# Attention scores two pairs ahead instead of one, and ScalarE's exponentials ahead of its copies, in a decode-step kernel

## Chip, cores and metric

One Trainium2 chip (trn2), one of its cores. The metric is device time in microseconds (us) of one launch of the whole kernel; less is better.

## The reference, cut to what matters

One layer of a hybrid model is computed for a prompt of 1024 tokens and for eight short samples: an input projection, an mLSTM group, a sparse-attention group, gates, an output projection and a norm, all in fp32. The change is in the prompt's attention. There each block of 128 queries (a tile) attends in three ways: to compressed keys, to selected blocks of keys (with 1024 tokens all blocks are selected, so this is plain causal attention) and to a window of 512.

```python
s_c = jnp.einsum('bqhgd,bnhd->bqhgn', q, kv_c[:, :, 0]) * scale
p_c = masked_softmax(s_c, ...)
o_c = jnp.einsum('bqhgn,bnhd->bqhgd', p_c, kv_c[:, :, 1])
...
s_s = jnp.einsum('bqhgd,bqhsd->bqhgs', q_rot, ks) * scale
p_s = masked_softmax(s_s, ...)
o_s = jnp.einsum('bqhgs,bqhsd->bqhgd', p_s, vs)
...
s_w = jnp.einsum('bqhgd,bshd->bqhgs', q_rot, kv_win[:, :, 0]) * scale
p_w = masked_softmax(s_w, mask_w)
o_w = jnp.einsum('bqhgs,bshd->bqhgd', p_w, kv_win[:, :, 1])
return gates[..., 0:1] * o_c + gates[..., 1:2] * o_s + gates[..., 2:3] * o_w
```

## The kernel before

The kernel runs in stages: projections with the mLSTM steps woven in (until about 580 us), the prompt's attention (to about 810 us), the samples, and the output projection. Every engine has its own instruction list, written out by hand; engines meet only at semaphores, and each works its list strictly in the order written.

**The attention stage.** There are eight query tiles i, and eight pairs per tile: two branches (selected, window) times four heads g of a group. `pair(p)` (L572) gives for the running number p the tile, branch, g, first key block k0 and number of key blocks nb. A pair stands for two heads h = 0, 1 (one per key-value group), worked side by side. nb is i+1 in the selected branch and at most 5 in the window branch, so pairs 0 to 31 (tiles 0 to 3) have nb = 1, 2, 3, 4, and all later pairs five or more.

For each pair the work goes round four engines:

- **TensorE**, `scores(p)` (L2181): matmuls of queries and keys (L2196) and the causal mask added by a small matmul (L2202), into a score bank of PSUM. It raises `s_done`.
- **VectorE**, `max_of(p, h)` (L1613, instruction L1616): the negated row maximum. It raises `s_max`.
- **ScalarE**, `exps(p, h)` (L1169, instruction L1176 and its accumulator read): the exponential and its sum, into the weights buffer `pp[p % 2]`. It raises `s_exp`.
- **VectorE**, `scale(p, h)` (L1619): the reciprocal of the sum (L1625) and the scaling by it and by the gate (L1627). It raises `p_scaled`.
- **TensorE**, `turn_weights(p, h)` (L2205, instruction L2215): transposes of the weights, one per key block, into PSUM banks 4 and 5 in turn.
- **ScalarE**, `take_turned(p, h)` (L1179, instruction L1189): the copy of the transposed weights to SBUF (`VV` or `MT`).
- **TensorE**, `values(q, half)` (L2218, instruction L2228): weights times values for two pairs together, a step later, summed in bank 6.

**Score banks.** `score_bank` (L578) gives each h two banks; with nb up to 4 the pairs alternate between them by p % 2, with nb of 5 or more one pair takes both. So with nb up to 4 the scores of pair p+2 need the bank of pair p, and `scores` waits on `s_exp` for it (L2194); with nb over 4 it waits for the exponential of the pair before (L2191). The statistics `nmax` and `sums` have four places, u % 4 with u = 2p + h.

**Woven in** are, once per tile, parts of the next tile's compressed branch. On TensorE `aux(i+1, part)` stands at the end of pairs 0, 1, 3 and 5 of a tile: transposes of the queries (L2090), compressed scores (L2097, L2099), transposes of rotated queries (L2106), transposes of the compressed weights (L2112). On ScalarE `aux_act` (L1124) stands after pairs 0, 2, 3 and 5: copy of the queries (L1127), exponential of the compressed scores (L1130), copy of rotated queries (L1133), copy of the transposed weights (L1139). On VectorE `shift_compressed` (L1557 to L1559) stands in pair 1, `sum_compressed` (L1569 to L1573) in pair 2, `take_outputs` of the tile before (L1634) in pair 1. GpSimd rotates queries (L882 to L885) and scales the compressed weights (L923). In pair 2 TensorE also starts bank 6 with the compressed output (L2249). SyncE meanwhile loads pages for the samples (L721); its third such load waits for the scores of tile 0 (`s_done`, L758).

The three lists of the loop, cut to what sets the order. TensorE, in pair p:

```python
scores(p + 1)
turn_weights(p, 0)
...
values(p // 2 - 1, p % 2)
turn_weights(p, 1)
```

ScalarE has copy of (p, 0), exponentials of p+1, copy of (p, 1); VectorE has both maxima of p+1 and then both scalings of p+1. In the profile `XT` holds most of the attention's buffers (weights, statistics, queries), `PS` is PSUM, `KTR` the transposed keys, `KVN` the values, `cst` holds the identity matrix.

Of the kernel before, what the change touches and what calls it, by code (L numbers as in the profile page):

```python
# [19 lines left out]
NT = T // P  # L20
# [5 lines left out]
NH, ND, KVH = 8, 64, 2  # L26
# [150 lines left out]
def build(nc, I, O):  # L177
    ctx = ExitStack()
    with ctx:
# [353 lines left out]
        PAIRS = 8  # L533
# [38 lines left out]
        def pair(p):  # L572

            i, br, g = p // PAIRS, p // GQ % 2, p % GQ
            k0 = max(0, i - WB) if br else 0
            return i, br, g, k0, i + 1 - k0

        def score_bank(p, h):  # L578

            return 2 * h + (p % 2 if pair(p)[4] <= 4 else 0)  # L580

        turn_count, turns = [], 0
        for p in range(NT * PAIRS):
# [383 lines left out]
        def _(act):  # L967
# [69 lines left out]
            for u in range(8):  # L1037
                n = first_tile(u // 4) + 3 * (u % 4)
# [18 lines left out]
            for i in range(NT):  # L1057
                n = first_tile(3) + i
# [4 lines left out]
            for i in range(NT):  # L1063
                n = first_tile(4) + i
# [77 lines left out]
            for r in range(TILES[8]):  # L1142
                n = first_tile(8) + r
# [25 lines left out]
            def exps(p, h):  # L1169

                nb, u = pair(p)[4], 2 * p + h
                act.wait_ge(s_max, u + 1)
                if p >= 2:

                    act.wait_ge(p_turned, turn_count[u - 3])
                nc.scalar.activation(pp[p % 2][h][:, 0:nb * P], bank(score_bank(p, h), -(-nb // 4))[:, 0:nb * P], ACT.Exp,  # L1176
                                     bias=nmax[:, u % 4:u % 4 + 1], accum_out=sums[:, u % 4:u % 4 + 1]).then_inc(s_exp, 1)

            def take_turned(p, h):  # L1179

                i, br, g, k0, nb = pair(p)
                q = p // 2
                if q >= 2:

                    act.wait_ge(pv_done, q - 1)
                for j in range(0, nb, 4):
                    n, y = min(4, nb - j), turn_count[2 * p + h] + j // 4
                    act.wait_ge(p_turned, y + 1)
                    nc.scalar.activation(pt[q % 2][:, h, j:j + n, g % 2 * P:(g % 2 + 1) * P],  # L1189
                                         bank(4 + y % 2)[:, 0:n * P].rearrange("p (k t) -> p k t", k=n), ACT.Copy)\  # L1190
                        .then_inc(pt_ready, 1)
# [3 lines left out]
            aux_act(0, 3)  # L1195
            for p in range(NT * PAIRS):
                i = p // PAIRS
                take_turned(p, 0)
                if p + 1 < NT * PAIRS:
                    for h in range(KVH):  # L1200
                        exps(p + 1, h)
                take_turned(p, 1)
                if i + 1 < NT and p % PAIRS in ACT_AUX:
                    aux_act(i + 1, ACT_AUX.index(p % PAIRS))
# [129 lines left out]
        def _(dve):  # L1334
# [102 lines left out]
            for i in range(NT):  # L1437
                n = first_tile(2) + i
# [3 lines left out]
            for i in range(NT):  # L1442
                n = first_tile(4) + i
# [132 lines left out]
            for r in range(TILES[8]):  # L1576
                n = first_tile(8) + r
# [35 lines left out]
            def max_of(p, h):  # L1613
                nb, u = pair(p)[4], 2 * p + h
                dve.wait_ge(s_done, u + 1)
                nc.vector.tensor_reduce(nmax[:, u % 4:u % 4 + 1], bank(score_bank(p, h), -(-nb // 4))[:, 0:nb * P], AX.X, ALU.max,  # L1616
                                        negate=True).then_inc(s_max, 1)
# [16 lines left out]
                nc.vector.tensor_tensor(kt[:, :, tt], bank(6).rearrange("p (g t) -> p g t", g=GQ), gnt[:, :, tt],  # L1634
                                        ALU.mult).then_inc(on_ready, 1)

            for h in range(KVH):
                max_of(0, h)
            for h in range(KVH):
                scale(0, h)  # L1640
            for p in range(NT * PAIRS):
                i = p // PAIRS
                if p + 1 < NT * PAIRS:
                    for h in range(KVH):
                        max_of(p + 1, h)
                    if p % PAIRS == 1 and i:
                        take_outputs(i - 1)
                    for h in range(KVH):
                        scale(p + 1, h)
                if i + 1 < NT and p % PAIRS == SHIFT:  # L1650
                    shift_compressed(i + 1)
                if i + 1 < NT and p % PAIRS == SUM:
                    sum_compressed(i + 1)
# [279 lines left out]
        def _(pe):  # L1933
# [150 lines left out]
            def aux(i, part):  # L2084

                if part == 0:
                    if i:
                        pe.wait_ge(ptc_ready, i)
                    for g in range(GQ):
                        ins = nc.tensor.transpose(bank(aux_bank(i, part))[:, g * P:(g + 1) * P], qn[:, i, g * P:(g + 1) * P], ident)  # L2090
                    ins.then_inc(q_turned, 1)
                elif part == 1:
                    pe.wait_ge(qraw_ready, i + 1)
                    pe.wait_ge(masks_ready, 1)
                    for g in range(GQ):
                        b = bank(aux_bank(i, part))[:, g * P:(g + 1) * P]
                        mm(b, qraw_of(i)[:, g * P:(g + 1) * P], kc_bd, start=True, stop=False)  # L2097
                        mask = masks[:, K_CMP + i * NCMP:K_CMP + (i + 1) * NCMP].unsqueeze(1).broadcast_to([P, KVH, NCMP])
                        ins = mm(b.rearrange("p (h n) -> p h n", h=KVH), idb, mask, start=False, stop=True)  # L2099
                    ins.then_inc(sc_done, 1)  # L2100
                elif part == 2:
                    pe.wait_ge(q_rot, i + 1)
                    if i:
                        pe.wait_ge(sc_read, i + 1)
                    for g in range(GQ):
                        ins = nc.tensor.transpose(bank(aux_bank(i, part))[:, g * P:(g + 1) * P], qn[:, i, g * P:(g + 1) * P], ident)  # L2106
                    ins.then_inc(qr_turned, 1)
                else:
                    pe.wait_ge(pc_scaled, i + 1)
                    pe.wait_ge(qz_ready, i + 1)  # L2110
                    for g in range(GQ):
                        ins = nc.tensor.transpose(bank(aux_bank(i, part))[:, g * P:(g + 1) * P], pc[:, g * P:(g + 1) * P], ident)  # L2112
                    ins.then_inc(pct_turned, 1)

            for g, (name, c0, width) in enumerate(GROUPS):
# [11 lines left out]
                for r in range(TILES[g]):  # L2127
                    n = first_tile(g) + r
# [107 lines left out]
            pe.wait_ge(evac_act, evacuated(ALL - 1, "act"))  # L2236
            pe.wait_ge(evac_dve, evacuated(ALL - 1, "dve"))
            aux(0, 3)
            for p in range(NT * PAIRS):
                i = p // PAIRS  # L2240
                if p + 1 < NT * PAIRS:
                    scores(p + 1)
                turn_weights(p, 0)
                if p % PAIRS == 2:

                    pe.wait_ge(ptc_ready, i + 1)
                    if i:
                        pe.wait_ge(on_ready, i)
                    mm(bank(6), vc_bd, ptc, start=True, stop=False, skip_group_check=True).then_inc(oc_done, 1)  # L2249
                if p >= 2:  # L2250
                    values(p // 2 - 1, p % 2)
                turn_weights(p, 1)
                if i + 1 < NT and p % PAIRS in AUX:
                    aux(i + 1, AUX.index(p % PAIRS))
# [276 lines left out]
```

## Time and profile before

| what | us |
|---|---|
| median of 3 runs | 1086.29 |
| lowest and highest of them | 1084.59, 1086.70 |
| profiled execution, its time | 1080.76 |
| profiled execution, its span (first to last instruction) | 1079.0 |

The profile records one execution: for each engine which instruction ran when, from which source line, and what ended the idle time before it. "x4" behind a row means that so many like instructions stand together in it. Records of matmuls overlap, since they are pipelined. TensorE's clock was granted at 0.996 of full speed on average.

### The profile page before, as it was taken

Reading aid. Unit: us, or ns where it says so; the run is one execution under the profiler, and the core shown is the slowest. Engines: PE = TensorE matmul, PEld = TensorE weight load, DVE = VectorE, ACT = ScalarE, POOL = GpSimd, SP = SyncE. Lnnn points to the kernel's source line nnn. Section 1 sums busy time; section 2 is a strip of 40 time slices with the busy share of each in tenths; the row PEclk is TensorE's granted clock in tenths of the full one; section 3 lists DMA queues with packets and bytes.
Section 4 is the critical chain, followed back from the end, with each engine's and each line's share of the span. In section 5 each row is a group of like instructions: output and inputs, shape, how many; then the busy total and the mean of one; then the engine's idle time right before and its main releaser. Section 6 shows DMA issues by size and latency. Waiting matters only on the chain.

```text
span 1079.0 us, 14564 instructions
## 1 busy us (share of the span) xinstructions
PE 1036.1 (96%) x5353; PEld 620.3 (57%) x5353; DVE 473.4 (44%) x1041; ACT 335.4 (31%) x816; POOL 68.0 (6%) x173
## 2 busy tenths in 40 slices
PE   4999999999999999999999999999999899999997
PEld 3556664444445555578675555666656688445443
DVE  5454333100112222232345888777766466453542
ACT  5421110000001111111104677667766542122121
POOL 1000000000000001112001010100200410000000
PEclk9999999999999999999999999999999999999999
DMA  9402001030402124163101300000020658533512
GB/s 320 180 2 77 1 7 72 0 100 1 81 0 92 28 40 97 35 122 67 55 1 46 106 7 2 1 2 1 2 79 2 155 168 237 176 118 106 168 47 77
DMA packets 83917, 77.49 MB, mean 72 GB/s; under 512 B 29362, under 2 KB 68446, under 8 KB 83782
## 3 DMA queue, kind: packets, MB, share of 16 engines
q1 hardware_dynamic: 72470, 61.84, 19.0%
q10 hardware_dynamic: 11376, 14.72, 5.4%
q8 instruction: 43, 0.70, 0.3%
q14 instruction: 28, 0.23, 0.1%
HBM read 66.59 MB, written 14.10 MB: 75 GB/s over the span
## 4 chain that ended last, share of the span: by engine, by line
PE 86%; DVE 6%; DMA 2%; ACT 2%; issue 2%; SPq 1%; ACTq 0%; DVEq 0%
PE PS L2140 28%; PE PS L2133 14%; PE PS L2382 9%; PE PS L2196 7%; PE PS L2215 6%; PE PS L2228 6%; PE PS L2069 2%; PE PS L2202 1%; DMA WR<-in_w_out 1%; PE PS L2055 1%; PE PS L2411 1%; DMA out_s_C<-GM 1%; SPq L728 1%; PE PS L2138 1%; PE PS L2097 1%
## 5 line engine op out<-in xcount | busy, mean ns | idle before, releaser
L2140 PE MATMUL PS<-WR,XT 128*128 128x512 f32 (+1 forms) x768 | 306.9, 558 | 0.0
L2140 PEld LDWEIGHTS PS<-WR,XT 128*128 128x128 f32 x768 | 144.4, 191 | 147.3 <-issue 144.2
L2133 PE MATMUL PS<-XT,WR 128*128 128x352 f32 x576 | 173.0, 460 | 2.1 <-ACT QN L1046 2.1
L2133 PEld LDWEIGHTS PS<-XT,WR 128*128 128x128 f32 x576 | 108.7, 191 | 61.0 <-ACT QN L1046 2.6
L1616 DVE TENSOR_REDUCE XT<-PS 128x1 f32<-128x640 f32 (+7 forms) x128 | 84.4, 701 | 27.2 <-PE PS L2202 26.7
L2196 PE MATMUL PS<-KTR,XT 64*128 64x512 f32 (+3 forms) x352 | 79.1, 508 | 0.4 <-ACT XT L1176 0.2
L1176 ACT ACTIVATE XT<-PS,XT 128x640 f32<-128x640 f32 (+7 forms) x96 | 66.7, 701 | 9.0 <-DVE XT L1616 8.8
L2215 PE MATMUL PS<-cst,XT 128*128 128x128 f32 x396 | 61.9, 280 | 4.3 <-DVE XT L1627 3.2
L2382 PE MATMUL PS<-WR,KT 128*128 128x512 f32 x128 | 61.0, 599 | 1.6 <-DMA WR<-in_w_out 1.6
L2382 PE MATMUL PS<-WR,QT 128*128 128x512 f32 x128 | 61.2, 599 | 0.0
L1627 DVE TENSOR_SCALAR XT<-XT,small 128x640 f32<-128x640 f32 (+7 forms) x96 | 53.8, 560 | 3.5
L1189 ACT ACTIVATE MT<-PS 128x512 f32<-128x512 f32 (+3 forms) x96 | 41.1, 466 | 40.6 <-PE PS L2215 40.4
L2215 PEld LDWEIGHTS PS<-cst,XT 128*128 128x128 f32 x396 | 42.4, 141 | 18.3 <-issue 12.3
L2196 PEld LDWEIGHTS PS<-KTR,XT 64*128 64x128 f32 x352 | 36.6, 186 | 26.4 <-issue 16.6
L1446 DVE SCALAR_TENSOR_TENSOR KTR<-KTR,PS 128x512 f32<-128x512 f32 x8 | 5.5, 688 | 104.1 <-ACT KTR L1069 104.1
L1189 ACT ACTIVATE VV<-PS 128x512 f32<-128x512 f32 (+3 forms) x96 | 41.3, 469 | 31.4 <-PE PS L2215 31.3
L2382 PEld LDWEIGHTS PS<-WR,KT 128*128 128x128 f32 x128 | 22.6, 191 | 25.3 <-issue 22.7
L1046 ACT ACTIVATE QN<-PS 128x352 f32<-128x352 f32 (+1 forms) x24 | 10.7, 457 | 82.4 <-PE PS L2133 81.5
L2228 PE MATMUL PS<-MT,KVN 128*64 128x256 f32 x264 | 35.3, 394 | 0.8 <-ACT MT L1189 0.8
L2228 PE MATMUL PS<-VV,KVN 128*64 128x256 f32 x264 | 35.1, 391 | 0.0
L2382 PEld LDWEIGHTS PS<-WR,QT 128*128 128x128 f32 x128 | 22.4, 191 | 21.9 <-issue 21.5
L1293 ACT ACTIVATE KTR<-PS 128x512 f32<-128x512 f32 x16 | 9.5, 595 | 81.7 <-PE PS L2382 81.6
(471 smaller groups left out, 1212.3 us busy)
## 6 DMA issues: line engine op xcount, KB each, us to landing
WR<-in_w_in SPq DMA_DIRECT2D x24, 512.0 KB, 7.7
WR<-in_cache_kv_cmp SPq DMA_DIRECT2D x56, 128.0 KB, 2.5
MT<-row_factors ACTq DMA_DIRECT2D x16, 256.0 KB, 7.0
WR<-in_w_in SPq DMA_DIRECT2D x32, 128.0 KB, 3.3
QN<-in_cache_kv_win SPq DMA_DIRECT2D x8, 512.0 KB, 5.8
out_y_prompt<-MT ACTq DMA_DIRECT2D x8, 512.0 KB, 2.9
out_s_kv_win<-in_cache_kv_win SPq DMA_DIRECT2D x1, 4064.0 KB
XT<-in_x_prompt ACTq DMA_DIRECT2D x6, 512.0 KB, 4.2
```

Of the source, the lines that this page charges most:

```text
L728: sp.dma_start(pages[j][:, n, :], src.rearrange("o p x h d -> (o p) (x h d)")).then_inc(page_in, 16)
L1176: nc.scalar.activation(pp[p % 2][h][:, 0:nb * P], bank(score_bank(p, h), -(-nb // 4))[:, 0:nb * P], ACT.Exp, bias=nmax[:, u % 4:u % 4 + 1] ...
L1189: nc.scalar.activation(pt[q % 2][:, h, j:j + n, g % 2 * P:(g % 2 + 1) * P], bank(4 + y % 2)[:, 0:n * P].rearrange("p (k t) -> p k t", k=n) ...
L1616: nc.vector.tensor_reduce(nmax[:, u % 4:u % 4 + 1], bank(score_bank(p, h), -(-nb // 4))[:, 0:nb * P], AX.X, ALU.max, negate=True).then_inc ...
L1627: nc.vector.tensor_scalar(pp[p % 2][h][:, 0:nb * P], pp[p % 2][h][:, 0:nb * P], s1, gates[:, i, gc:gc + 1], op0=ALU.mult, op1=ALU.mult).th ...
L2069: ins = mm(bank(c)[:, 0:2 * NCMP], wc[:, c, s, :, :].rearrange("p f e -> p (f e)"), cx[:, c, :, s, :], start=s == 0, stop=s == 7)
L2133: ins = mm(b[:, 0:THIRD], w[:, k, r // 3 * P:(r // 3 + 1) * P], xt[:, k, r % 3 * THIRD:(r % 3 + 1) * THIRD], **f)
L2140: ins = mm(b[:, 0:width], xt[:, k, r * P:(r + 1) * P], w[:, k, :], **f)
L2196: mm(bank(score_bank(p, h) + j // 4)[:, 0:n * P], qz_of(i)[r, g, :], ktr[r, br, (k0 + j) * P:(k0 + j + n) * P], start=True, stop=not (j + ...
L2215: ins = nc.tensor.transpose(bank(4 + y % 2)[:, k * P:(k + 1) * P], pp[p % 2][h][:, (j + k) * P:(j + k + 1) * P], ident)
L2228: ins = mm(bank(6)[h * ND:(h + 1) * ND, x], v, pt[q % 2][:, h, k, :], start=False, stop=br == 1 and k == nb - 1, skip_group_check=True)
L2382: ins = mm(bank(2 + 3 * half), (qt if c < 4 else kt)[:, c % 4, i * P:(i + 1) * P], wo[:, c, half * 512:half * 512 + 512], start=c == 0, st ...
```

## The change

`scored_by(p)` is new: it says up to which pair the scores are issued by pair p. For pairs 0 to 29 that is p+2, for pair 30 it is 31, afterwards p+1. TensorE issues the scores of pair 1 before the loop, then in pair p those that are new by `scored_by`: those of pair p+2 in pairs 0 to 29, none in pair 30, those of pair p+1 from pair 31 on. VectorE takes the maxima in the same order, two pairs ahead of the pair in hand, and still scales pair p+1 after them. ScalarE, where pair p+1 has up to four key blocks (p up to 30), does both exponentials of p+1 ahead of both copies of p.

```diff
+        def scored_by(p):
+
+            return min(p + 2 if p + 2 < NT * PAIRS and pair(p + 2)[4] <= 4 else p + 1, NT * PAIRS - 1)
...
             for p in range(NT * PAIRS):
                 i = p // PAIRS
-                take_turned(p, 0)
+                early = p + 1 < NT * PAIRS and pair(p + 1)[4] <= 4
+                if not early:
+                    take_turned(p, 0)
                 if p + 1 < NT * PAIRS:
                     for h in range(KVH):
                         exps(p + 1, h)
+                if early:
+                    take_turned(p, 0)
                 take_turned(p, 1)
...
-            for h in range(KVH):
-                max_of(0, h)
+            for p in range(2):
+                for h in range(KVH):
+                    max_of(p, h)
             for h in range(KVH):
                 scale(0, h)
             for p in range(NT * PAIRS):
                 i = p // PAIRS
                 if p + 1 < NT * PAIRS:
-                    for h in range(KVH):
-                        max_of(p + 1, h)
+                    for n in range(scored_by(p - 1) + 1 if p else 2, scored_by(p) + 1):
+                        for h in range(KVH):
+                            max_of(n, h)
...
             aux(0, 3)
+            scores(1)
             for p in range(NT * PAIRS):
                 i = p // PAIRS
-                if p + 1 < NT * PAIRS:
-                    scores(p + 1)
+                for n in range(scored_by(p - 1) + 1 if p else 2, scored_by(p) + 1):
+                    scores(n)
                 turn_weights(p, 0)
```

## Rows read from the trace of the kernel before

**Rows 1.** The page: busy time, share of the span and instructions of each engine.

```profile
PE 1036.1 (96%) x5353; PEld 620.3 (57%) x5353; DVE 473.4 (44%) x1041; ACT 335.4 (31%) x816; POOL 68.0 (6%) x173
```

**Rows 2.** Windows: stretch, its length, busy us (instructions) by engine, clock, DMA share.

```profile
575.00:596.00 21.00, 18.34 (x107) 11.09 (x106) 14.79 (x55) 11.27 (x45) 3.62 (x6) 0.93 0.23 72
596.00:619.00 23.00, 21.64 (x148) 11.83 (x146) 18.75 (x64) 16.92 (x65) 2.59 (x5) 0.99 0.33 107
619.00:644.00 25.00, 24.27 (x166) 13.08 (x164) 20.57 (x57) 18.02 (x54) 2.79 (x5) 1.00 0.04 12
644.00:673.00 29.00, 29.00 (x193) 15.64 (x190) 23.79 (x57) 21.15 (x53) 2.65 (x5) 1.00 0.00 1
```

**Rows 3.** Waits of TensorE from 579 to 673 us: total us, times, longest.

```profile
PE PS L2215 <- DVE XT L1627: 3.2, 4, 1.2
PE PS L2112 <- DVE SGN L1585: 0.9, 1, 0.9
```

**Rows 4.** Timeline of the first pairs: start, us, engine and line, count, [idle before].

```profile
582.63 0.78 PE L2215 MATMUL PS<-cst,XT 128*128 128x128 f32 x2
...
583.78 0.49 PE L2196 MATMUL PS<-KTR,WR 64*128 64x128 f32 x4
...
585.05 0.33 PE L2215 MATMUL PS<-cst,MT 128*128 128x128 f32 x1 [0.20 <-DVE MT L1627]
```

**Rows 5.** Timeline of tile 0 around pair 4, VectorE, GpSimd and TensorE.

```profile
590.07 0.69 DVE L1569 TENSOR_REDUCE XT<-STG 128x8 f32<-128x512 f32 x1
...
591.32 0.48 DVE L1616 TENSOR_REDUCE XT<-PS 128x1 f32<-128x128 f32 x2
591.49 1.04 POOL L923 TENSOR_TENSOR STG<-STG,XT 128x512 f32<-128x512 f32 x1 [5.78 <-DVE XT L1573]
...
592.13 0.16 DVE L1625 RECIPROCAL XT<-XT 128x1 f32<-128x1 f32 x1 [0.33 <-ACT XT L1176]
...
592.33 0.35 DVE L1627 TENSOR_SCALAR XT<-XT,small 128x128 f32<-128x128 f32 x1
...
592.74 0.33 PE L2215 MATMUL PS<-cst,XT 128*128 128x128 f32 x1 [1.24 <-DVE XT L1627]
592.79 0.35 DVE L1627 TENSOR_SCALAR XT<-XT,small 128x128 f32<-128x128 f32 x1
```

**Rows 6.** Timeline, the first transposes of tile 1 (pair 8).

```profile
600.87 0.44 PE L2215 MATMUL PS<-cst,XT 128*128 128x128 f32 x2 [0.40 <-DVE XT L1627]
```

**Rows 7.** Timeline of tile 1, pairs 10 to 12, on TensorE, ScalarE and VectorE.

```profile
607.72 0.44 PE L2215 MATMUL PS<-cst,XT 128*128 128x128 f32 x2
...
608.73 0.38 ACT L1189 ACTIVATE MT<-PS 128x256 f32<-128x256 f32 x1
...
608.99 0.64 ACT L1130 ACTIVATE STG<-STG 128x512 f32<-128x512 f32 x1
...
610.92 0.75 DVE L1616 TENSOR_REDUCE XT<-PS 128x1 f32<-128x256 f32 x2
...
611.96 0.16 DVE L1625 RECIPROCAL XT<-XT 128x1 f32<-128x1 f32 x1 [0.30 <-ACT XT L1176]
...
612.63 0.44 PE L2215 MATMUL PS<-cst,XT 128*128 128x128 f32 x2 [0.87 <-DVE XT L1627]
```

**Rows 8.** Timeline of tile 2, pair 20, on VectorE.

```profile
633.87 1.02 DVE L1616 TENSOR_REDUCE XT<-PS 128x1 f32<-128x384 f32 x2
...
635.16 0.16 DVE L1625 RECIPROCAL XT<-XT 128x1 f32<-128x1 f32 x1 [0.27 <-ACT XT L1176]
```

**Rows 9.** Timeline of TensorE, scores with five key blocks: pair 32, and a later pair.

```profile
672.59 1.90 PE L2196 MATMUL PS<-KTR,XT 64*128 64x512 f32 x8
...
686.95 1.35 PE L2196 MATMUL PS<-KTR,XT 64*128 64x512 f32 x8
```

**Rows 10.** Windows around two stretches of low TensorE clock (columns as in rows 2).

```profile
593.10:596.60 3.50, 3.50 (x17) 2.07 (x17) 1.98 (x10) 2.08 (x12) 0.00 (x0) 0.51 0.38 115
876.00:880.00 4.00, 2.02 (x12) 0.97 (x11) 1.92 (x6) 0.00 (x0) 0.69 (x2) 0.98 0.40 110
```

## The prediction

> **What bounds the kernel now.** I read the page first: TensorE is busy 96% of the span, no other engine over 44% [rows 1]. So the change can only gain what TensorE loses by waiting, in the stretch where the order changes. Next the windows [rows 2]: four query tiles with one to four key blocks run from about 581 to 673 us; TensorE's idle time there is 2.66 us in the first window (0.90 of it before the pairs begin, [rows 3]), 1.36, 0.73 and 0. The list of TensorE's waits in this stretch names one releaser for 3.2 us in 4 times: the transpose of the weights (L2215) waits for VectorE's scaling (L1627) [rows 3]. That is my ceiling for plain idle time; waits under about 0.2 us, hidden between overlapping matmul records, come on top.
>
> What leads to those waits? In tile 0 [rows 5] VectorE works through the sums of the compressed branch (L1569 to L1573, from 590.07), only then takes the maxima of pair 4 (591.32); ScalarE's exponential follows, the reciprocal at 592.13, the scaling at 592.33, and TensorE, idle for 1.24 us, transposes at 592.74. The same pattern returns in tile 1 [rows 7] and tile 2 [rows 8]; in tile 3 it is covered by longer matmuls. A different wait stands at the handover from one to two key blocks: TensorE idles 0.40 us before pair 8's first transpose [rows 6].
>
> **The change, part by part.** Only pairs 0 to 31 of 64 have up to four blocks (tiles 4 to 7 have five and more in one branch and five in the other). No instruction is added or removed; scores, maxima and exponentials move.
>
> I count at the transposes. From pair 0 to pair 30 the new program has always one more set of scores behind it than the old one at the same transpose; it gets that back in pair 30, which issues none. So a transpose that is later by less than its set of scores (0.54 us with one block, pitch 583.78 to about 584.32 [rows 4]) is a gain.
>
> *Start.* VectorE now takes the maxima of pair 1 before it scales pair 0. TensorE's scores of pair 1 end right before its first transpose at 582.63 [rows 4]; the two maxima take 0.48, reciprocal and scaling 0.55 [rows 5]: the first transpose moves from 582.63 to about 583.65. TensorE does pair 2's scores meanwhile (0.54). The second transpose needs 0.46 more of VectorE (592.33 to 592.79, [rows 5]): 584.10. VectorE then has two maxima and two scalings, 0.48 and 0.92, before pair 1's second transpose: about 585.5, against 585.05 [rows 4]; TensorE's query transposes and pair 3's scores fit in. 0.45 later with 0.54 more done: a gain of **0.1** (bounds: a loss of 0.5, if scores of pair 2 must wait for both exponentials, to a gain of 0.4).
>
> *Tile 0, pair 4.* TensorE still does scores, transpose, L2249, values and transpose after the compressed scores before ScalarE can copy pair 2's second half and do the compressed exponential, for which the sums wait; the sums take 1.25 (590.07 to 591.32). Up to there nothing moves. Behind the sums stand now two maxima of pair 5 (0.48), reciprocal and scaling of pair 4 (0.5), in place of one maximum, exponential with its accumulator read, reciprocal and scaling (591.32 to 592.68). From the first maximum's end (half of the 0.48) to the reciprocal was 0.57 us; it becomes one more maximum, 0.24. Gain **0.3** (bounds 0.1 to 0.9, the latter if the sums started at once).
>
> *Handover to tile 1.* The recorded wait is 0.40 [rows 6], and I allow 0.27 more for waits too short for a record at pairs 7 and 8. Two pairs ahead covers them, but pair 10's scores must wait for pair 8's second exponential, which follows two maxima of 256 elements (0.75, [rows 7]); there I estimate that half is given back. Gain **0.35** (0 to 0.67).
>
> *Tile 1, pair 12.* Here ScalarE's queue matters [rows 7]: pair 10's second transposes ended at 608.16, but its copy ran at 608.73 because two exponentials stood ahead, and the compressed exponential only at 608.99. With the exponentials of pair 11 done earlier, the copy goes at about 608.2 and the compressed exponential ends near 609.2; VectorE, without its wait for pair 11's exponentials, is free then too. Sums (1.25) to 610.5, maxima of pair 13 (0.75) to 611.25, reciprocal and scaling (612.63 less 0.67 from the reciprocal at 611.96) to 611.9, transposes there against 612.63: gain **0.7** (0.3 to 1.1).
>
> *Tile 2, pair 20.* The compressed exponential is not earlier (its copy waited for TensorE). 0.78 from the first maximum's end (634.38) to the reciprocal (635.16) becomes one maximum, 0.51 [rows 8]: gain **0.3** (0.25 to 0.73, its whole wait). *Tile 3:* no idle time before (29.00 busy of 29.00, [rows 2]), none to gain, and by the same walk none new.
>
> *Pair 32.* The first scores with five blocks need all four score banks free, so they waited for pair 31's second exponential: 1.90 us [rows 9], where the same set takes 1.35 without a wait. Now that exponential was done a pair earlier: gain **0.55** (0.4 to 0.6). From there the order is the old one, one pair ahead, and shifts as a whole.
>
> *What is moved past what.* SyncE's third page load waits for pair 7's scores, now one pair earlier; its data is used after the attention. GpSimd's rotation and product follow the same releasers. ScalarE's copies of p wait behind the exponentials of p+1, whose inputs are ready by then except right after the compressed exponential; there the copy of pair 3 comes two exponentials later, and is read only after pair 4's transpose. I price all of this at nothing; without that cover a copy costs its 0.38 (two blocks, [rows 7]) per pair.
>
> Sum: 0.1+0.3+0.35+0.7+0.3+0.55 = **2.3 us**. The profiled execution took 1080.76 us (span 1079.0), 5.5 less than the median of the runs, 1086.29; I take the difference over to the median: **1084.0**.
>
> A rule to weigh. VectorE's scaling beside GpSimd's product (L923, 1.04 us from 591.49): the scaling at 592.33 took 0.35 although GpSimd ran until 592.53, the same as the one at 592.79 beside an idle GpSimd [rows 5], so I add nothing. The Trainium skill, "SBUF — State Buffer" (the single rule), calls the port that VectorE and GpSimd share an exclusive lock held for a whole instruction. By it the scaling, which now starts some 0.3 us sooner after the sums, would wait for GpSimd's end, and the gains of tiles 0 and 1 would be 0.8 us smaller together: a sum of 1.5, 1084.8, still within my likeliest case.
>
> **Rivals.**
> *Low clock avoided.* From 593.1 to 596.6 TensorE was granted 1.2 GHz (0.51 in the window) after the stretch with its longest idle time; the other such stretch, at 880, also follows idle time (2.02 busy of 4.00) [rows 10]. It was busy throughout these 3.50 us, so up to half, 1.75, is lost against 2.4 GHz; I take 1.5, since waits of the step before would swallow some. In my walk tile 0 idles only 0.3 us less there, so I leave it; if the gap no longer sets it off, the sum is 3.8: 1082.5. The Trainium skill, "TensorE: Matmul & The Clock Gate" (Part 1), has the clock set by how busy the engine was recently; the trace agrees.
> *The waits only change their name.* If behind the sums the maxima of pair p+2 cost as much as the exponential saved, and tile 1's copy gains nothing, only pair 32 and half the handover stay: 0.8 us, 1085.5. For it: VectorE is busy 18.75 of 23.00 us in tile 1 [rows 2]. Against it: the measured 0.57 and 0.78 beside 0.24 and 0.51.
> *All waits go, and the low clock:* 3.2 recorded, about 2 too short for a record (an estimate from the 0.27 above at each of eight places), 0.55 and 1.5: 7.3 us, 1079.0.
> *Slower: VectorE's order.* Each scaling now stands behind a maximum that waits for scores issued after the previous exponential. Its slack per pair is what TensorE's work exceeds VectorE's by, 0.36 to 0.65 us in tiles 1 to 3 (windows of about eight pairs, [rows 2]), and the set of scores in between, 0.54 or more. If latencies eat that slack, every pair pays; at 0.15 us on each of 31 pairs that is 4.7 against 2.3: 1088.7. It decides from 0.07 us per pair, where it eats the gain, and is slower beyond 0.2% from 0.15. For it: at the start exactly this costs 1.0 us before the transpose. Against: the slack just worked out.
>
> **How the numbers follow.** Likeliest case (1.2 to 3.2 us gained) 0.50; low clock avoided 0.20; names change 0.16; all goes 0.05; slower order 0.09. A measurement of this kernel can tell about 0.2%, 2.2 us. My sum lies just on that bound, so the likeliest case splits 0.28 faster, 0.22 same. Faster: 0.28+0.20+0.05 = 0.53; same: 0.22+0.16 = 0.38; slower 0.09. Range: 1081.5 leaves out most of the case in which all goes, 1087.0 leaves out the slower order; the runs before lie 1084.59 to 1086.7 themselves.
>
> **What would show it.** In the new profile: TensorE's idle time before L2215 at pairs 4, 12 and 20 present but shorter; none at pair 8; scores of pair 32 in 1.35 us; the first transpose of pair 0 about 1.0 us later after its scores; VectorE's idle time before L1625 gone from pairs 2 to 31; ScalarE's exponentials of p+1 ahead of the copies of p. The forecast is wrong if pair 4 or 12 waits as long as before, if L2215 waits in most pairs, or if the windows at 1.2 GHz have changed in number.

## The result and the profile after

| | before | after |
|---|---|---|
| median of 13 runs, us | 1082.60 | 1079.47 |
| lowest and highest, us | 1080.72, 1086.70 | 1075.38, 1081.61 |
| profiled execution: time, span, granted clock | 1080.76, 1079.0, 0.996 | 1081.61, 1079.8, 0.990 |

The ratio is 0.9962 with a 95% interval of 0.995 to 0.9974 (the medians alone give 0.9971): faster by about 0.4%, 3 to 4 us. The three runs that the prediction started from (1084.59 to 1086.70) are among the 13 of before; the other ten are mostly lower. The profiled execution of after is the slowest of its 13. Its idle time in the attention is smaller all the same, which is the first thing to read. In the windows (stretch, its length, busy us (instructions) of TensorE, its weight loads, VectorE, ScalarE, GpSimd, then granted clock as a share of full speed, DMA share, GB/s) TensorE idles 2.54 us up to 596, then 0.55, 0.36 and 0; before it was 1.36 and 0.73 in the same second and third windows [rows 2].

```profile
579.00:596.00 17.00, 14.46 (x99) 9.12 (x98) 12.70 (x51) 10.67 (x46) 3.00 (x6) 0.93 0.30 89
596.00:619.00 23.00, 22.45 (x143) 11.90 (x141) 18.19 (x61) 16.56 (x60) 2.72 (x5) 0.90 0.34 107
619.00:644.00 25.00, 24.64 (x166) 13.08 (x165) 20.55 (x59) 17.81 (x52) 2.72 (x5) 1.00 0.04 12
644.00:673.00 29.00, 29.00 (x194) 16.31 (x195) 23.02 (x57) 21.59 (x53) 2.60 (x5) 1.00 0.00 1
593.60:600.40 6.80, 6.80 (x31) 3.77 (x29) 3.91 (x17) 3.49 (x16) 0.00 (x0) 0.50 0.35 105
```

The last line shows what hides much of the gain in this execution: TensorE ran at 1.2 GHz (0.50 of 2.4) from 593.6 to 600.4, twice as long as before [rows 10], right behind its longest wait. The whole span has six such stretches, as long together as seven of the one before, against three before. One of the six lies in the four tiles; four of the others lie between 859 and 915 us, in the samples, which the change does not touch.

TensorE's waits from 579 to 673 us (total us, times, longest): the transpose of the weights (L2225, once L2215) still waits for VectorE's scaling (L1635, once L1627), 2.4 us in place of 3.2 [rows 3] (and of 0.2 more, once, on the buffer `MT`). VectorE's reciprocal (L1633, once L1625), which waited 10.0 us in 29 times for ScalarE's exponential, waits for it once.

```profile
PE PS L2225 <- DVE XT L1635: 2.4, 5, 1.2
PE PS L2122 <- DVE SGN L1593: 0.9, 1, 0.9
```

The same list for VectorE, before and after:

```profile
DVE XT L1625 <- ACT XT L1176: 10.0, 29, 0.6
DVE XT L1633 <- ACT XT L1180: 1.4, 1, 1.4
```

Timeline, pair 0 and pair 4 (start, us, engine, line, count, [idle before]). The first transpose is at 583.56, 0.93 later than before [rows 4], as forecast.

```profile
581.87 0.49 PE L2206 MATMUL PS<-KTR,WR 64*128 64x128 f32 x4
...
582.51 0.49 PE L2206 MATMUL PS<-KTR,WR 64*128 64x128 f32 x4
582.56 0.49 DVE L1624 TENSOR_REDUCE XT<-PS 128x1 f32<-128x128 f32 x2 [0.88 <-PE PS L2212]
...
583.56 0.78 PE L2225 MATMUL PS<-cst,XT 128*128 128x128 f32 x2 [0.34 <-DVE XT L1635]
...
585.45 0.33 PE L2225 MATMUL PS<-cst,MT 128*128 128x128 f32 x1
...
590.38 0.69 DVE L1577 TENSOR_REDUCE XT<-STG 128x8 f32<-128x512 f32 x1 [0.36 <-ACT STG L1134]
...
590.77 0.82 PE L2206 MATMUL PS<-KTR,WR 64*128 64x128 f32 x4
...
591.63 0.48 DVE L1624 TENSOR_REDUCE XT<-PS 128x1 f32<-128x128 f32 x2
591.79 1.04 POOL L927 TENSOR_TENSOR STG<-STG,XT 128x512 f32<-128x512 f32 x1 [5.15 <-DVE XT L1581]
592.03 0.15 DVE L1633 RECIPROCAL XT<-XT 128x1 f32<-128x1 f32 x1
...
592.22 0.70 DVE L1635 TENSOR_SCALAR XT<-XT,small 128x128 f32<-128x128 f32 x1
...
592.98 0.33 PE L2225 MATMUL PS<-cst,XT 128*128 128x128 f32 x1 [1.17 <-DVE XT L1635]
593.03 0.34 DVE L1635 TENSOR_SCALAR XT<-XT,small 128x128 f32<-128x128 f32 x1
```

In pair 4 the first scaling takes 0.70 beside GpSimd's product, the second, beside an idle GpSimd, 0.34. TensorE's wait is 1.17, hardly less than the 1.24 of before [rows 5].

Pairs 8, 12, 20 and 32, each from its own timeline:

```profile
602.36 0.44 PE L2225 MATMUL PS<-cst,XT 128*128 128x128 f32 x2 [0.17 <-DVE XT L1635]
...
610.02 0.62 ACT L1134 ACTIVATE STG<-STG 128x512 f32<-128x512 f32 x1
...
611.92 0.75 DVE L1624 TENSOR_REDUCE XT<-PS 128x1 f32<-128x256 f32 x2
612.08 1.04 POOL L927 TENSOR_TENSOR STG<-STG,XT 128x512 f32<-128x512 f32 x1 [5.91 <-DVE XT L1581]
...
612.77 0.50 DVE L1635 TENSOR_SCALAR XT<-XT,small 128x256 f32<-128x256 f32 x1
...
613.33 0.44 PE L2225 MATMUL PS<-cst,XT 128*128 128x128 f32 x2 [0.38 <-DVE XT L1635]
613.38 0.41 DVE L1635 TENSOR_SCALAR XT<-XT,small 128x256 f32<-128x256 f32 x1
...
636.36 0.55 PE L2225 MATMUL PS<-cst,XT 128*128 128x128 f32 x3 [0.36 <-DVE XT L1635]
...
671.97 1.51 PE L2206 MATMUL PS<-KTR,XT 64*128 64x512 f32 x8
```

The scores with five blocks take 1.51, not 1.90 [rows 9].

**How executions are compared below.** Kernels named a_ are edits of the changed kernel, those named b_ of the kernel before; each is explained below, and line numbers shift by a few between them. I measure from the first scores of pair 0 to the first transpose of pair 8, 16, 24 and 32 (starts in the timeline, subtracted). In kernels with TensorE's new order one set of scores more lies ahead of the first three of these points, so there a kernel may be later than before and still have gained; at pair 32 all are level, and from there to pair 63 every kernel takes the same (159.14 before, 159.17 after, 159.18 in a_after).

| profiled execution | to pair 8 | 16 | 24 | 32 | stretches at 1.2 GHz in it |
|---|---|---|---|---|---|
| before | 21.16 | 42.00 | 67.78 | 99.12 | 1 |
| after | 22.66 | 42.86 | 68.48 | 98.14 | 1 of double length |
| a_after (the same kernel) | 21.06 | 41.26 | 66.88 | 96.54 | 1 |
| a_scale_first | 21.15 | 42.21 | 67.99 | 97.65 | 1 |
| a_pool_wait | 19.77 | 39.89 | 65.50 | 95.17 | 0 |
| a_fill | 21.16 | 41.37 | 66.98 | 96.65 | 1, ahead of the filler |
| b_fill | 20.24 | 41.10 | 66.88 | 98.21 | 0 |
| a_act_undone | 23.35 | 45.64 | 73.57 | 104.76 | 1 |
| b_act_only | 21.44 | 42.84 | 69.10 | 100.58 | 1 |
| a_best | 19.09 | 39.12 | 64.16 | 93.82 | 0 |

What one stretch costs here differs. In b_fill the added work fits whole into the idle time before pair 4 (its first transpose comes 13.03 us after the first scores, 13.02 before), so 99.12 less 98.21 is the price of the stretch in the kernel before: 0.91 us. Between a_after and the profiled execution of after it is 1.60.

### The profile page after: what moved, and what is told of

Read it like the earlier page. It is cut to its first block, busy times and chain, and to the rows that moved or that the text cites. A ratio compares the mean times of both kernels' runs of the same rounds, so it can differ in the third digit from the quotient of the medians.

```text
span 1079.8 us, 14564 instructions
## 1 busy us (share of the span) xinstructions
PE 1040.5 (96%) x5353; PEld 625.1 (58%) x5353; DVE 471.6 (44%) x1041; ACT 335.8 (31%) x816; POOL 68.2 (6%) x173
## 4 chain that ended last, share of the span: by engine, by line
PE 90%; DVE 5%; ACT 2%; issue 1%; POOL 1%; DMA 0%; SPq 0%; ACTq 0%; DVEq 0%; POOLq 0%
PE PS L2150 28%; PE PS L2143 14%; PE PS L2393 10%; PE PS L2206 7%; PE PS L2225 6%; PE PS L2238 6%; PE PS L2079 3%; PE PS L2065 1%; PE PS L2212 1%; PE PS L2422 1%; PE PS L2107 1%; PE PS L2364 1%; PE PS L2148 1%; PE PS L2014 1%; PE PS L2027 1%
## 5 line engine op out<-in xcount | busy, mean ns | idle before, releaser
L2225 PE MATMUL PS<-cst,XT 128*128 128x128 f32 x396 | 61.9, 280 | 3.3 <-DVE XT L1635 2.4
L1635 DVE TENSOR_SCALAR XT<-XT,small 128x640 f32<-128x640 f32 (+7 forms) x96 | 54.0, 563 | 3.5
L2225 PEld LDWEIGHTS PS<-cst,XT 128*128 128x128 f32 x396 | 42.5, 141 | 17.1 <-issue 10.8
L2079 PE MATMUL PS<-VV,WR 128*128 128x128 f32 x256 | 34.4, 293 | 0.2 <-DVE XT L1557 0.2
```

The source lines that it names most:

```text
L1635: nc.vector.tensor_scalar(pp[p % 2][h][:, 0:nb * P], pp[p % 2][h][:, 0:nb * P], s1, gates[:, i, gc:gc + 1], op0=ALU.mult, op1=ALU.mult).th ...
L2079: ins = mm(bank(c)[:, 0:2 * NCMP], wc[:, c, s, :, :].rearrange("p f e -> p (f e)"), cx[:, c, :, s, :], start=s == 0, stop=s == 7)
L2225: ins = nc.tensor.transpose(bank(4 + y % 2)[:, k * P:(k + 1) * P], pp[p % 2][h][:, (j + k) * P:(j + k + 1) * P], ident)
```

## The experiments

The diffs below are shortened: calls for both heads stand in one line, and "..." and "(...)" stand for what is left out.

**Theory A:** the new order brings 2 to 3 us at an equal clock, and what is measured beyond that comes from fewer stretches at 1.2 GHz. **Its rivals:** the order brings all of it and the clock is chance; or the clock brings nearly all and the order little. A second question is which of the three engines' orders does it, and a third whether GpSimd's product holds up VectorE. Each kernel was run against the kernel before on the same chip: the first four together (before: median 1083.27 of 27 runs, mean granted clock 0.9912), the last four together (1083.33 of 29 runs, 0.9916). "At an equal clock" means this: over all runs of all kernels, times fitted with one value for each kernel and one common slope on the run's mean clock give 0.64 +/- 0.04 us more for each 0.001 less. This slope is an average over stretches wherever they fall; one stretch is 0.0016 of the mean clock, 1.0 us by the slope, where the stage showed 0.91 and 1.60.

**a_after: the changed kernel again,** with no edit, on the chip of the next three.

> The changed kernel again, beside the kernel before on the same chip, so that time can be set against the granted clock of each run. Theory A (the order gains about 2.5 us, the rest of the measured 3.9 us comes from fewer stretches at 1.2 GHz): at equal mean clock the two kernels differ by 2 to 3 us, and the mean clock of the runs of this one is higher by 0.001 or more. Theory B (the order gains all of it): at equal mean clock they differ by 3.5 to 4.5 us. Each stretch at 1.2 GHz costs about 1.4 us, 0.0016 of the mean clock.

Measured: 1080.34 (1078.56 to 1083.89), ratio 0.9972 (0.9955 to 0.9988). The means are 1083.69 and 1080.56, 3.1 us apart; the mean clock is 0.9929 against 0.9912, which by the slope is 1.1 us, and at an equal clock 2.07 +/- 0.44 us stay. In the stage, with one stretch at 1.2 GHz on both sides, 99.12 became 96.54: 2.58 us. So the order brings 2 to 3 us, and the 3.5 to 4.5 of theory B are ruled out. The other half of theory A is weaker: the clock's rise is 0.0017 +/- 0.0009, and the stretch in this profile begins at 583.7, ahead of the wait at pair 4.

**a_scale_first: VectorE scales pair p+1 before it takes the maxima of p+2,** and at the start pair 0 before the maxima of pair 1.

```diff
+            two = p + 2 < NT * PAIRS and pair(p + 2)[4] <= 4
+            if two: scale(p + 1, 0), scale(p + 1, 1)
             max_of(n, 0), max_of(n, 1)
-            scale(p + 1, 0), scale(p + 1, 1)
+            if not two: scale(p + 1, 0), scale(p + 1, 1)
```

> VectorE scales pair p+1 before it takes the maxima of pair p+2, all else as in the changed kernel. If the waits at pairs 4, 12 and 20 are VectorE's order after the compressed sums, they shrink by the two maxima: 0.48, 0.38 (all that is left) and 0.36 us, and the first transpose of pair 0 comes 0.5 to 0.9 us earlier: 1.5 to 2 us faster than the changed kernel. Rival: the scaling then meets GpSimd's product (L927) still earlier, waits for its end, and at pair 4 nothing is gained (the transpose stays 1.2 us behind the sums); then 0.7 to 1.2 us.

Measured: 1083.45, ratio 0.9998 (0.9986 to 1.001). Slower than the changed kernel, which neither expectation had. In the runs the gain is gone (0.35 +/- 0.41 us at an equal clock); in the stage 97.65 is 1.1 more than 96.54 and still 1.5 less than before. So the order that the slower rival blamed is right nearly everywhere. That maxima first lets ScalarE do its exponentials and frees score banks early is argued, not shown. The rows of pairs 4 and 12 say more. Directly behind the sums the scaling now starts level with GpSimd's product:

```profile
592.99 1.04 POOL L927 TENSOR_TENSOR STG<-STG,XT 128x512 f32<-128x512 f32 x1 [5.70 <-DVE XT L1581]
593.02 1.09 DVE L1635 TENSOR_SCALAR XT<-XT,small 128x128 f32<-128x128 f32 x1
...
594.17 0.33 PE L2231 MATMUL PS<-cst,XT 128*128 128x128 f32 x1 [1.17 <-DVE XT L1635]
...
612.40 1.04 POOL L927 TENSOR_TENSOR STG<-STG,XT 128x512 f32<-128x512 f32 x1 [6.25 <-DVE XT L1581]
612.43 1.16 DVE L1635 TENSOR_SCALAR XT<-XT,small 128x256 f32<-128x256 f32 x1
...
613.65 0.44 PE L2231 MATMUL PS<-cst,XT 128*128 128x128 f32 x2 [0.38 <-DVE XT L1635]
```

In pair 4 it takes 1.09 in place of 0.35 and ends 0.08 after GpSimd's; in pair 12 it takes 1.16 in place of 0.41 and ends 0.15 after. TensorE's wait at pair 4 is 1.17, the same as in after: starting the scaling earlier brought nothing there, as the rival expectation had it.

**a_pool_wait: GpSimd's product waits until VectorE has scaled pair 4 of the tile.**

```diff
+                if i:
+                    pool.wait_ge(p_scaled, 2 * (PAIRS * (i - 1) + 4) + 2)
                 pool.wait_ge(sum8_ready, i + 1)
```

> GpSimd's product of the compressed weights waits until pair 4 of the tile is scaled; all else as in the changed kernel. If VectorE's scaling of pair 4 took 0.70 in place of 0.35 us because the two engines cannot use their shared port at once, it takes 0.35 here and the transposes of pair 4 come 0.35 us earlier after the sums, those of pair 12 up to 0.2; 0.4 to 0.6 us faster in all at equal clock, too little for the total. Rival (the 0.70 has another reason): it stays at 0.70 and nothing moves.

Measured: 1080.67, ratio 0.9973 (0.996 to 0.9986); at an equal clock 0.1 less than a_after, within the error, so the runs show neither the 0.4 to 0.6 nor its absence. The rows are clear:

```profile
593.11 0.48 DVE L1626 TENSOR_REDUCE XT<-PS 128x1 f32<-128x128 f32 x2
...
593.69 0.35 DVE L1637 TENSOR_SCALAR XT<-XT,small 128x128 f32<-128x128 f32 x1
...
594.09 0.33 PE L2227 MATMUL PS<-cst,XT 128*128 128x128 f32 x1 [0.82 <-DVE XT L1637]
...
594.57 1.04 POOL L929 TENSOR_TENSOR STG<-STG,XT 128x512 f32<-128x512 f32 x1 [6.47 <-DVE XT L1637]
```

Same kernel, same place, the product moved away: the scaling is back from 0.70 to 0.35 and TensorE's wait goes from 1.17 to 0.82, the same 0.35. From pair 8's first transpose to pair 12's it takes 10.88 in place of 10.97, 0.09 more, which makes 0.44 in the two tiles.

**a_fill and b_fill: TensorE kept busy in tile 0.** The scores of one pair (pair 6 in the new order, pair 5 in the old) are computed three times in place of once, so the added work falls near the wait at pair 4. Only the last of the three counts, so the computation is unchanged.

```diff
+for r_ in range(3 if p == 6 else 1):
     mm(bank(...), qz_of(i)[r, g, :], ktr[...],
-       start=True, stop=not (j + n == nb or (old and j == 0)))
+       start=True, stop=(p == 6 and r_ < 2) or not (j + n == nb or (old and j == 0)))
```

> The score matmuls of pair 6 are done three times (same inputs, same bank), in the time in which TensorE idles before pair 4's transposes: 0.84 us more work inside an idle time of 1.17. If the stretches at 1.2 GHz from 593.6 us are set off by too little work of TensorE there, they are gone in most runs, and the mean clock rises by 0.0016 to 0.003: 1.3 to 2.5 us faster than the changed kernel although it does more. Rival: they stay, and the time is equal or 0.1 us longer.

Measured: 1079.38, ratio 0.9965 (0.9952 to 0.9978), six runs. Eight matmuls more, and not slower; mean clock 0.9937 against 0.9929 of a_after, less than the 0.0016 expected and within the error. In its profile the wait at pair 4 is 0.72 in place of 1.17, but the stretch at 1.2 GHz (at 584.3) came before the filler, so this profile can't show whether it prevents any.

> The kernel before with the score matmuls of pair 5 done three times (0.84 us of TensorE work in its idle time of 1.24 us before pair 4's transposes). If the change's higher mean clock (0.9929 against 0.9912) comes from the shorter idle time of tile 0, this kernel's mean clock is higher than that of the kernel before by 0.001 or more too, and it is 0.6 to 1.1 us faster. Rival (the clock differs for another reason or by chance): same mean clock within 0.0007, time the same or 0.1 us longer.

Measured: 1081.87, ratio 0.9994 (0.9978 to 1.0009). The kernel before, with the same added work, keeps its time: its mean clock is 0.9941 against 0.9916 (0.0025 +/- 0.0009 higher), worth 1.6 us by the slope, and at an equal clock it is 0.5 +/- 0.4 slower. The expected gain of 0.6 to 1.1 us is not shown. Its profile has none of these stretches in the four tiles. This fits the theory that less idle time in tile 0 raises the clock; b_act_only below speaks against it.

**a_act_undone: ScalarE's order as before, the rest of the change kept.**

```diff
-                early = p + 1 < NT * PAIRS and pair(p + 1)[4] <= 4
+                early = False
```

> The changed kernel with ScalarE's old order (copy, exponentials, copy); scores and maxima stay two pairs ahead. Theory A: the scores of pair p+2 need the exponentials of p, which now stand behind the copy of pair p-1's first half; what ScalarE's order gave is at most the earlier compressed exponential in tiles 0 and 1, so T8 to T16 grows by 0.3 to 0.6 us and the stage by 0.5 to 1 us. Rival: without the new order the scores wait on ScalarE in every pair, and the whole gain goes (2.5 us).

("T8 to T16" there is the time from pair 8's first transpose to pair 16's.) Measured: 1086.62, ratio 1.0032 (1.0018 to 1.0047), slower than before. From pair 8 to 16, 24 and 32 it takes 22.29, 27.93 and 31.19 us, where the changed kernel takes 20.20, 25.62 and 29.66. At an equal clock it is 5.2 +/- 0.4 us slower than the kernel before and 7.2 slower than a_after, where theory A had 0.5 to 1 and the rival 2.5. The rival had the mechanism right. The timeline where tile 3 begins (copy of pair 23, exponentials of pair 24, scores of pair 26) shows a closed ring:

```profile
649.67 0.50 PE L2225 MATMUL PS<-cst,XT 128*128 128x128 f32 x3
...
650.27 0.49 ACT L1193 ACTIVATE MT<-PS 128x384 f32<-128x384 f32 x1 [1.44 <-PE PS L2225]
650.65 0.68 ACT L1180 ACTIVATE XT<-PS,XT 128x512 f32<-128x512 f32 x1
...
651.31 0.69 ACT L1180 ACTIVATE XT<-PS,XT 128x512 f32<-128x512 f32 x1
...
651.48 1.36 PE L2206 MATMUL PS<-KTR,XT 64*128 64x512 f32 x3 [0.25 <-ACT XT L1180]
```

ScalarE's exponentials stand behind its copy, the copy waits for TensorE's transposes (1.44 idle), and TensorE's next scores need the bank that the exponentials free. The list of waits names it, and with it a releaser that the changed kernel's list does not have:

```profile
PE PS L2225 <- DVE XT L1635: 1.7, 4, 0.9
PE PS L2206 <- ACT XT L1180: 1.3, 3, 0.8
```

The recorded waits (3.0) are fewer than what is lost (104.76 against 96.54): the rest may lie below the overlap of matmul records, which is argued, not shown.

**b_act_only: the kernel before with ScalarE's new order alone** (`early` as in the change, `scored_by` left out).

```diff
             for p in range(NT * PAIRS):
                 i = p // PAIRS
-                take_turned(p, 0)
+                early = p + 1 < NT * PAIRS and pair(p + 1)[4] <= 4
+                if not early:
+                    take_turned(p, 0)
                 if p + 1 < NT * PAIRS:
                     for h in range(KVH):
                         exps(p + 1, h)
+                if early:
+                    take_turned(p, 0)
                 take_turned(p, 1)
```

> The kernel before with ScalarE's new order alone (both exponentials of p+1, then both copies of p), scores one pair ahead. Theory A: the copy of pair p is needed before pair p+1's transposes and now waits for an exponential whose scores are only just issued; slower than before by 1 to 4 us. Rival: the copies have slack, and it is the same within 0.5 us or faster by 0.3.

Measured: 1082.43, ratio 1.0006 (0.9989 to 1.0023); at an equal clock 1.4 +/- 0.4 slower than before, in the stage 100.58 against 99.12. TensorE's transposes now wait for ScalarE's copy, which frees their PSUM bank and stands behind the exponentials:

```profile
PE PS L2219 <- ACT MT L1189: 2.7, 4, 1.2
PE PS L2219 <- DVE XT L1631: 2.1, 2, 1.4
```

The wait at pair 4 is 1.43, longer than in any other profile here, and a stretch at 1.2 GHz begins behind it, at 594.1. Yet the mean clock of its runs is 0.9933, as much above the kernel before (0.0017 +/- 0.0009) as a_after's; a_act_undone's is 0.9938. So a kernel that waits more than the one before shows the same rise, and the rise can't be put down to less idle time in tile 0.

Neither half of the change gains by itself: two pairs ahead without ScalarE's order is 5.2 slower at an equal clock, ScalarE's order without it 1.4 slower, both together 2.1 faster.

**a_best: the change, and three things that the runs suggested.** GpSimd's wait of a_pool_wait; at the start the maxima of pair 0, its scaling, then the maxima of pair 1; and scaling ahead of maxima in one pair per tile, the one behind the sums (tiles 0 to 3), where GpSimd's product is now out of the way.

```diff
+                if i:
+                    pool.wait_ge(p_scaled, 2 * (PAIRS * (i - 1) + 4) + 2)
...
-            max_of(0, h), max_of(1, h)
+            max_of(0, h)
             scale(0, h)
+            max_of(1, h)
...
+                    first = p % PAIRS == SUM + 1 and pair(p + 2)[4] <= 4
+                    if first: scale(p + 1, 0), scale(p + 1, 1)
                     max_of(n, 0), max_of(n, 1)
-                    scale(p + 1, 0), scale(p + 1, 1)
+                    if not first: scale(p + 1, 0), scale(p + 1, 1)
```

> The changed kernel with GpSimd's product behind pair 4's scalings, VectorE scaling pair 0 before pair 1's maxima, and VectorE scaling pairs 4, 12 and 20 before the maxima of the pair after. If the remaining waits are these three, the stage from the first scores to pair 32's transposes shrinks by 0.35 (start), 0.35 and 0.1 (port), 0.45, 0.3 and 0.36 (order): 1.5 to 1.9 us, and the kernel is 1 to 2 us faster than the changed one. Rival: as in the kernel that scales first everywhere, the score banks come free later and the gain goes; then within 0.5 us of the changed one.

Measured: 1076.43 (1075.19 to 1078.30, six runs), ratio 0.9938 (0.9919 to 0.9956), 6.7 us by the means below the kernel before; at an equal clock 4.0 +/- 0.6, which is 1.9 more than a_after, as expected. The other 2.7 go with a mean clock of 0.9958. In the stage 93.82, with no stretch at 1.2 GHz and 0.6 us left of the 2.4 us of waits for the scaling:

```profile
PE PS L2233 <- DVE XT L1637: 0.4, 1, 0.4
PE PS L2233 <- DVE MT L1637: 0.2, 1, 0.2
```

```profile
579.00:596.00 17.00, 15.51 (x112) 9.78 (x110) 13.79 (x56) 11.63 (x53) 2.81 (x6) 1.00 0.30 91
596.00:619.00 23.00, 23.00 (x154) 12.52 (x152) 20.34 (x68) 17.64 (x63) 2.71 (x5) 1.00 0.37 107
619.00:644.00 25.00, 25.00 (x168) 13.28 (x167) 20.59 (x57) 18.27 (x53) 2.71 (x5) 1.00 0.04 12
```

Beside the two other executions without a stretch in the stage it is 1.35 below a_pool_wait, which has the first of the three things (95.17), and 4.4 below b_fill, which has the old order (98.21).

## Why the prediction was right or wrong

**Direction and the sum of the order: right, in part by luck.** 2.3 us were forecast; 2.07 +/- 0.44 at an equal clock and 2.58 in the stage were measured. The mechanism holds: exponentials leave VectorE's path (its 29 waits for them became one), and what TensorE gained stands at the places named. The sizes miss both ways and nearly cancel:

- *Start:* 0.1 forecast, about 0.3 found by pair 3. The first transpose is 0.93 later, as worked out (1.0), and pair 1's second one comes at 585.45, not at 585.5. But a set of scores with one block costs 0.64 (581.87 to 582.51), not the 0.54 taken; pair 3's first transpose is 0.37 later with one such set more done.
- *Tile 0, pair 4:* 0.3 forecast, 0.1 found (from pair 3's first transpose to pair 4's 3.10 before, 2.99 after). The walk was right up to the reciprocal (592.03 in that execution, 0.40 after the start of the maxima, where it was 0.81 [rows 5]), but the scaling took 0.70. **This is where the weighed rule was judged wrongly.** I took the 0.35 of the scaling at 592.33 as a sign that it runs free beside the product that ended at 592.53. That row could not tell: held scalings of this size end 0.08 to 0.09 after the product, which would be 592.62 at the latest, and this one, by its own 0.35, was to end at 592.68 anyway. The one that starts 0.03 after the product takes 1.09. I compared a duration where I should have compared ends. The Trainium skill, "SBUF — State Buffer" (Who interferes with whom), holds the shared port pair of the two engines to be an exclusive lock. The trace agrees; the sum worked out by it, 1.5 us, had too large a loss, 0.8 in the two tiles, where a_pool_wait gave 0.35 and 0.09 back.
- *Handover, pair 8:* 0.35 forecast, about 0.4 found: from pair 7's first transpose to pair 8's 1.90 in b_fill and 1.47 in a_pool_wait, the executions without a stretch there, each with one set of two blocks in between.
- *Pair 12:* 0.7 forecast, 0.79 found (from pair 8's first transpose 11.76 before [rows 6, 7], 10.97 after). The walk holds step by step: the compressed exponential starts 7.66 after pair 8's first transpose, where it was 8.12. *Pair 20:* 0.3 forecast, 0.37 found.
- *Pair 32:* 0.55 forecast, 0.39 found (1.90 to 1.51): the set does not take 1.35 there. The term was mis-sized because the 1.35 was read at another pair.

**The time: wrong, by two steps.** The forecast was 1084.0 with 1081.5 as its low end; 1079.47 was measured, 4.5 less. Of these 3.7 are the first step, and 0.8 is the gain itself (3.1 in place of 2.3), the second.

- *"I take the difference over to the median."* The median of three runs, 1086.29, was 3.7 above that of 13, 1082.60, and 5.5 above the profiled execution. The same subtraction from 1082.60 gives 1080.3. The range had room for the unknown costs of the change and none for where the three runs stood among all runs. With 1080.76 and three runs from 1084.59 to 1086.70 on the page, the spread to be allowed for was already some 6 us wide.
- *The low clock left as it was.* The sum has it at nothing; I gave it to a rival at 0.20, all or nothing, for a gain of 1.5. It is neither. The one stretch that the rival removes cost 0.91 in the kernel before, not 1.5, and the number of stretches varies from run to run. The mean clock of a_after is higher by 0.0017 +/- 0.0009, worth 1.1 us. The total by medians, 3.1 us, and by means in a_after, also 3.1, lies between the likeliest case (2.3) and that rival (3.8). Why the mean clock is higher stays open, as b_act_only has the same rise. Which execution is profiled decides what one sees: the profiled one of after has more such stretches than before, not fewer.

**The rivals.** *Waits only change name:* false as a whole (2.07 against 0.8), true of pair 4. *Slower by VectorE's order:* false. The order it suspected is what makes the exponentials early; turned round everywhere it costs the gain in the runs (a_scale_first). Turned round in the one pair behind the sums, and at the start, it was part of a_best; these two together brought 1.35 in the stage, and were not run apart. *All waits go:* not by this change; a_best comes nearest, with 5.3 us less in the stage than before, 0.9 of it the stretch.

**"What would show it".** Seen as written: pairs 4, 12 and 20 still wait (1.17, 0.38, 0.36); the first transpose comes about 1 us later; VectorE's waits before the reciprocal are gone; exponentials stand ahead of copies. Not as written: pair 8 keeps a wait of 0.17; pair 32 takes 1.51, not 1.35; pair 4 waits nearly as long as before; and the number of stretches at 1.2 GHz changed. The last two were named as signs that the forecast is wrong. The larger miss, the step to the median, had no sign of its own.

**What stays open.** Part of the gain may end in a wait of the last stage. TensorE waits there for the load of the output weights: 1.6 us in the profile of before, none in that of after, 2.1 in a_after, 2.8 in a_best, but 3.4 in b_fill and 0.9 in a_pool_wait. With one profile for each kernel I can't say how much of the stage's gain is lost there on average. Whether idle time in tile 0 sets off the low clock is open too: b_fill's mean clock speaks for it, b_act_only's against it. In a_after, a_fill and a_act_undone the stretch begins at about 584, before the wait at pair 4, and most stretches of the ten profiles lie outside the four tiles. No run isolates one wait and counts stretches over many executions.

## What to carry to other kernels

Scores further ahead free nothing unless every engine that stands between two uses of a bank does that work ahead too: look for the instruction that frees the bank and for what is queued in front of it. Where two engines may exclude each other, compare the ends of their instructions, not their durations: an operation that ends right behind the other's end may have been held, even at its usual duration, and moving the other away tells (a_pool_wait). And before a difference of a few tenths of a per cent is added to a median, ask how far the profiled execution lies from it; a gap larger than the difference belongs in the range.

## What was not expected of the hardware

- The run-to-run spread of this kernel goes mostly with its clock. The fit gives 0.64 us for each 0.001 of mean clock, and the runs of after go from 1075.38 (0.997) to 1081.61 (0.990). In the stage, one more stretch at 1.2 GHz cost 1.60 us in the changed kernel (98.14 against 96.54) and 0.91 in the kernel before (99.12 against 98.21 in b_fill).
- Added TensorE work can be free. Eight more matmuls in tile 0 fit whole into a wait of 1.24 us (pair 4's transpose at 13.03 in place of 13.02), and the kernel before kept its time (1081.87, ratio 0.9994). The Trainium skill, "TensorE: Matmul & The Clock Gate" (Part 1), ties the clock to recent activity. The traces agree in part: in before, after and b_act_only a stretch at 1.2 GHz begins within 1.5 us of the end of the longest wait; the mean clocks of b_fill and b_act_only, one with less idle time and one with more, both rose.
- A VectorE scaling between SBUF buffers (128 by 256, fp32) took 0.41 us alone, 0.50 when it began in the last third of GpSimd's product and 1.16 when it began with it; of 128 by 128 it took 0.35, 0.70 and 1.09. Held ones ended 0.08 to 0.15 after the product. VectorE's maxima read from PSUM, and its reciprocals of one column, took their usual 0.48 and 0.15 beside the same product.
